# Differential attention: scores from stacked high and low parts, and a new order of the vector work

**Profiler page.** One profiled execution on the slowest core, in us unless ns is written; L12 is line 12 of the kernel. 1 busy time (PEld: TensorE's weight loads), 2 busy tenths in 40 slices (PEclk: granted clock), 3 DMA queues, 4 the chain that ended last, 5 costly groups with the idle time before them and its releaser, 6 DMA issues.

```text
span 2337.9 us, 39043 instructions
## 1 busy us (share of the span) xinstructions
PE 2293.1 (98%) x13234; PEld 1907.9 (82%) x13234; DVE 1463.5 (63%) x2476; ACT 1209.9 (52%) x2606; POOL 1197.8 (51%) x834
## 2 busy tenths in 40 slices
PE   8999999999999999999999999999999999999998
PEld 7888888888877778778898988888766998988886
DVE  5554555555667776773554666787685624667686
ACT  5343334334655556654644754544576744645453
POOL 4544344442443334433662478786422742587885
PEclk9999999999999999999999999999999999999999
DMA  5333333332432222222531224233323431233331
GB/s 191 118 102 101 96 104 109 100 100 64 140 95 91 90 67 83 85 71 77 166 122 64 91 82 133 83 113 95 91 69 104 143 101 55 91 121 96 99 109 72
DMA packets 126554, 232.82 MB, mean 100 GB/s; under 512 B 17200, under 2 KB 17456, under 8 KB 126384
## 3 DMA queue, kind: packets, MB, share of 16 engines
q1 hardware_dynamic: 123536, 220.08, 29.8%
q10 hardware_dynamic: 2848, 10.49, 1.3%
HBM read 208.48 MB, written 2.10 MB: 90 GB/s over the span
## 4 chain that ended last, share of the span: by engine, by line
PE 64%; issue 18%; POOL 9%; DVE 5%; ACT 2%; DVEq 1%; ACTq 1%; DMA 0%; POOLq 0%
PE PS L614 56%; POOL wl L573 8%; PE PS L683 3%; PE PS L671 2%; POOL w L573 2%; PE PS L678 1%; PE PS L638 1%; DVE H L2141 1%; DVEq L2022 1%; DVE work L2174 0%; DVEq L2175 0%; DVE ul L2131 0%; ACT work L1402 0%; DMA raw<-tiles_dram 0%; DVE work L2055 0%
## 5 line engine op out<-in xcount | busy, mean ns | idle before, releaser
L573 POOL TENSOR_TENSOR wl<-raw,wh 128x512 fp32r<-128x512 f32 x502 | 716.6, 1451 | 848.9 <-ACT wh L1378 457.5
L614 PE MATMUL PS<-uh,wh 128*128 128x512 f32 (+1 forms) x2088 | 761.1, 365 | 1.9 <-DVE ul L2074 0.9
L614 PE MATMUL PS<-uh,wl 128*128 128x512 f32 (+1 forms) x2088 | 747.6, 358 | 0.0
L614 PE MATMUL PS<-ul,wh 128*128 128x512 f32 (+1 forms) x2088 | 746.9, 358 | 0.0
L614 PEld LDWEIGHTS PS<-uh,wh 128*128 128x128 f32 x2088 | 396.3, 190 | 76.8 <-issue 14.8
L614 PEld LDWEIGHTS PS<-uh,wl 128*128 128x128 f32 x2088 | 396.1, 190 | 58.2
L614 PEld LDWEIGHTS PS<-ul,wh 128*128 128x128 f32 x2088 | 396.5, 190 | 54.0 <-issue 0.5
L573 POOL TENSOR_TENSOR wl<-diagonals,wh 128x512 fp32r<-128x512 f32 x212 | 295.4, 1417 | 177.2 <-ACT wh L1378 137.5
L614 PE MATMUL PS<-wh,forms 128*128 128x512 f32 x784 | 241.3, 389 | 0.0
L1378 ACT ACTIVATE wh<-raw 128x512 fp32r<-128x512 f32 x312 | 178.7, 622 | 95.8 <-PE PS L614 84.4
L1542 ACT ACTIVATE work<-PS 128x512 f32<-128x512 f32 x120 | 71.7, 598 | 297.7 <-PE PS L614 228.9
(11 more groups left out here) (278 smaller groups left out, 3512.2 us busy)
## 6 DMA issues: line engine op xcount, KB each, us to landing
raw<-tiles_dram SPq DMA_DIRECT2D x534, 256.0 KB, 2.7
diagonals<-tiles_dram SPq DMA_DIRECT2D x212, 256.0 KB, 3.0
work<-work SPq DMA_DIRECT2D x296, 64.0 KB, 2.0
gB<-post_dram ACTq DMA_DIRECT2D x8, 512.0 KB, 3.9
H<-x_dram SPq DMA_DIRECT2D x4, 512.0 KB, 5.9
H<-x_dram ACTq DMA_DIRECT2D x4, 512.0 KB, 5.2
work<-mem_dram ACTq DMA_DIRECT2D x2, 1024.0 KB, 7.2
out_dram<-H ACTq DMA_DIRECT2D x4, 512.0 KB, 2.7
```

Of the source, the lines that this page charges most:

```text
L573: nc.gpsimd.tensor_tensor(w_of(wl, slot)[:, hc], src[:, hc], w_of(wh, slot)[:, hc].bitcast(F32), ALU.subtract).then_inc(lo_ready, 1)
L614: last = nc.tensor.matmul(out, a, b, start=start and m == 0, stop=stop and m == 2, skip_group_check=goes_on)
```

**Starting point.**

- time, median of 3: 2338.8 us
- profiled execution's own time: 2339.67 us
- its span: 2337.9 us
- granted TensorE clock: 0.998 of full speed
- PE busy: 2293.1 us (98%)
- VectorE busy: 1463.5 us (63%)
- ScalarE busy: 1209.9 us (52%)
- GpSimd busy: 1197.8 us (51%)
- DMA: 100 GB/s mean
- from 645 to 885 us (the differential mixer and its neighbours): PE busy: 235.90 of 240.00 us, clock 1.00
- the same stretch: VectorE, ScalarE, GpSimd busy: 173.87, 126.87, 87.55 us

**Task.**

```python
def diff_mixer(h, w_in, lq1, lk1, lq2, lk2, subln, w_out, lambda_init):
    proj = h @ w_in
    ...
    q = rope(q, pos).reshape(B, S, DIFF_HEADS, 2, DIFF_QK_DIM)
    k = rope(k, pos).reshape(B, S, DIFF_HEADS, 2, DIFF_QK_DIM)
    ...
    def block(args):
        qblk, bi = args
        s = jnp.einsum('bqhcd,bkhcd->bchqk', qblk, k).astype(jnp.float32) * scale
        ...
        s = jnp.where(kpos[None, :] <= qpos[:, None], s, -jnp.inf)
        p = jax.nn.softmax(s, axis=-1)
        a = p[:, 0] - lam * p[:, 1]
        return jnp.einsum('bhqk,bkhd->bqhd', a.astype(v.dtype), v)
    ...
    o = rmsnorm(o, subln) * (1.0 - lambda_init)
    y = o.reshape(B, S, DIFF_WIDTH) * jax.nn.silu(gate)
    return y @ w_out
```

**Patch.** For head 0 the scores stay as they were. For heads 1 to 7, ScalarE copies the rotated queries and keys to high parts, GpSimd subtracts to get low parts, and eight DMAs lay them out as stacks over 128 partitions: the query stack of a map holds high and low parts on its two halves, the key stack holds the high parts on both halves and the low parts on both halves. A map is then two fp32r matmuls over 128 partitions, added in PSUM. On VectorE the keys' rotation of a stage moves from the stage's end to behind the maximum of unit 1; the weights of unit 1 and the maximum of unit 2 stand inside it; the weights of unit 2 come next, then norm and scaling of the former head, then the maximum of unit 3. In the diff, new buffers and semaphores are left out.

```diff
...
@@ -310,8 +316,11 @@
         dpt = H[:, :, :].rearrange("p n (h c) -> p n h c", h=2)
 
         def fraw(a): return wk(512 * (a % 2))
-        def fq(p): return wk(1024 + 512 * p)
-        def fk(p): return wk(2048 + 512 * p)
+        fq, fk = wk(1024), wk(1536)
+        first_q, first_k = wk(11264), wk(11776)
+        query_parts = work_parts[:, 2048:3072].rearrange("p (c n) -> p c n", c=2)
+        def query_stack(p, m): return w5[:, p, 512 * m:512 * m + 512]
+        def key_stack(p): return work_parts[:, 11264 + 2048 * p:13312 + 2048 * p].rearrange("p (m c n) -> p m c n", m=2, c=2)
         def fv(p): return wk(3072 + 512 * p).rearrange("p (t n) -> p t n", t=TT)
         fvt = wk(4096)
         def fgate(p): return wk(4608 + 512 * p)
@@ -522,12 +531,41 @@
                         swap_halves(draw(j), j, i * 10 + (j + 1))
             for n in range(N_D + 5, BASE["diff"] + 5):
                 load(n, n % 2)
-            with sp.Fori(0, HP) as i:
+            def stack_queries(p, parts):
+
+                sp.wait_ge(parts_lo, parts)
+                for m in range(2):
+                    for c in range(2):
+                        to = 64 * (m ^ c)
+                        sp.dma_start(query_stack(p, m)[to:to + 64, :].bitcast(F32),
+                                     query_parts[64 * m:64 * m + 64, c, :].bitcast(F32))\
+                            .then_inc(queries_stacked, 16)
+
+            def stack_keys(p, parts):
+
+                sp.wait_ge(parts_lo, parts)
+                for m in range(2):
+                    for to in (0, 64):
+                        sp.dma_start(key_stack(p)[to:to + 64, m, :, :].bitcast(F32),
+                                     key_parts[64 * m:64 * m + 64, :, :].bitcast(F32))\
+                            .then_inc(keys_stacked, 16)
+
+            def diff_loads(h, p, stacks=True):
+
                 for j in range(4):
-                    n = i * 4 + (BASE["diff"] + j + 5)
-                    load(n, (BASE["diff"] + j + 5) % 2)
+                    if stacks and j == 2:
+                        stack_queries(p, h * 2 - 1)
+                    if stacks and j == 3:
+                        stack_keys(p, h * 2)
+                    load(h * 4 + (BASE["diff"] + j + 5), (BASE["diff"] + j + 5) % 2)
                     if j < 2:
-                        swap_halves(fraw(j), j, i * 4 + (LIN["diff"] + j + 1))
+                        swap_halves(fraw(j), j, h * 4 + (LIN["diff"] + j + 1))
+
+            diff_loads(0, 0, stacks=False)
+            diff_loads(1, 1)
+            with sp.Fori(0, HP // 2 - 1) as i:
+                for p in range(2):
+                    diff_loads(i * 2 + (2 + p), p)
             def loads(first, end):
 
                 back = first - load_of(first)
@@ -592,7 +630,21 @@
                     rest(n, slot_of(n), form_source(n)[0])
 
             in_units = BASE["sw"] + 9
-            rests(N_D, BASE["x0"])
+            def low_part(parts, src, n):
+
+                pool.wait_ge(parts_hi, n)
+                nc.gpsimd.tensor_tensor(parts[:, 1, :], src, parts[:, 0, :].bitcast(F32), ALU.subtract).then_inc(parts_lo, 1)
+
+            d = BASE["diff"] + 4
+            rests(N_D, d + 3)
+            with pool.Fori(0, HP - 1) as i:
+                for j in range(4):
+                    if j == 2:
+                        low_part(query_parts, fq, i * 2 + 1)
+                    if j == 3:
+                        low_part(key_parts, fk, i * 2 + 2)
+                    rest(i * 4 + (d + 3 + j), slot_of(d + 3 + j), raw_of_tile(d + 3 + j))
+            rests(d + 3 + 4 * (HP - 1), BASE["x0"])
             rests(BASE["x0"], BASE["ff0"])
             ff_rests(0)
             rests(BASE["sw"], in_units)
@@ -930,9 +982,17 @@
 
             def diff_scores(A, p, u):
                 w = (u + 1) * P
+                if isinstance(A, int) and A == 0:
+                    scores(UNIT["diff"] + u,
+                           [(PS[:, SB0 + m, 0:w], first_q[64 * m:64 * m + 64, u * P:w],
+                             first_k[64 * m:64 * m + 64, 0:w], True, True) for m in range(2)])
+                    return
+                if u == 0:
+                    pe.wait_ge(queries_stacked, A * 64)
+                    pe.wait_ge(keys_stacked, A * 64)
                 scores(A * 4 + (UNIT["diff"] + u),
-                       [(PS[:, SB0 + m, 0:w], fq(p)[64 * m:64 * m + 64, u * P:w], fk(p)[64 * m:64 * m + 64, 0:w], True, True)
-                        for m in range(2)])
+                       [(PS[:, SB0 + m, 0:w], query_stack(p, m)[:, u * P:w], key_stack(p)[:, m, c, 0:w],
+                         c == 0, c == 1) for m in range(2) for c in range(2)])
 
             def diff_stage(L, A, par):
 
@@ -1645,6 +1705,11 @@
             def diff_pt(A, u):
                 pt(A * 4 + (UNIT["diff"] + u), fpt(u)[:, 0:(u + 1) * P], PS[:, TB0, 0:(u + 1) * P])
 
+            def high_part(parts, src, turned):
+
+                act.wait_ge(aux_taken, turned)
+                nc.scalar.activation(parts[:, 0, :], src, ACT.Copy).then_inc(parts_hi, 1)
+
             def diff_stage(L, A, par):
                 ap = 1 - par
                 former = A is not None and not (isinstance(A, int) and A == 0)
@@ -1655,6 +1720,8 @@
                         diff_exps(A - 1, par, 3)
                     n = L * 4 + (BASE["diff"] + j)
                     first = isinstance(L, int) and L == 0
+                    if j == 2 and not first:
+                        high_part(query_parts, fq, L * 3 + (AUX["diff"] + 1))
                     if not (first and j == 0):
                         split(n + 3, (slot_of(BASE["diff"]) + j + 3) % G_RING, (j + 3) % 2,
                               L * 2 + (BASE["diff"] // 2 + (j + 3) // 2 + 1), G_RING)
@@ -1674,6 +1741,8 @@
                         diff_pt(A - 1, 3)
                     if A is not None and j >= 1:
                         diff_pt(A, j - 1)
+                    if j == 2 and not first:
+                        high_part(key_parts, fk, L * 3 + (AUX["diff"] + 2))
                     if former and j == 1:
                         diff_squares(A - 1, par)
 
@@ -2194,7 +2263,7 @@
                 step()
                 sw_turned(dst)
 
-            def turn(dst, src, a, n_lin, n_swap, tmp, by_residue=False, between=None):
+            def turn(dst, src, a, n_lin, n_swap, tmp, by_residue=False, between=None, last_but_one=None):
 
                 def placed(x):
                     return x.rearrange("p (n r i) -> p n i r", n=TT, r=4) if by_residue else x
@@ -2207,6 +2276,8 @@
                     between()
                 dve.wait_ge(halves_swapped[a % 2], n_swap * 64)
                 v.tensor_tensor(placed(dst), plain(swp(a)), plain(sinT), ALU.mult)
+                if last_but_one is not None:
+                    last_but_one()
                 step()
                 v.tensor_tensor(dst, tmp, dst, ALU.subtract)
                 v.drain().then_inc(aux_taken, 1)
@@ -2385,8 +2456,10 @@
                                        ALU.mult, ALU.add)
                 v.drain().then_inc(probs_ready, 1)
 
-            def diff_rotate(L, a, par, between=None):
-                turn((fk if a else fq)(par), fraw(a), a, L * 4 + (LIN["diff"] + a + 1), L + 25, ftmp, between=between)
+            def diff_rotate(L, a, between=None, last_but_one=None):
+                to = (first_q, first_k) if isinstance(L, int) and L == 0 else (fq, fk)
+                turn(to[a], fraw(a), a, L * 4 + (LIN["diff"] + a + 1), L + 25, ftmp, between=between,
+                     last_but_one=last_but_one)
 
             def diff_values_in(A, p):
 
@@ -2405,18 +2478,17 @@
                     silu(fgate(ap), fgraw, fgexp, A * 4 + (LIN["diff"] + 4))
                     diff_max(A, 0)
                     diff_weights(A, ap, 0)
-                diff_rotate(L, 0, par)
+                diff_rotate(L, 0)
                 if A is not None:
                     diff_max(A, 1)
-                    diff_weights(A, ap, 1)
-                    if former:
-                        diff_norm(A - 1, par, between=lambda: diff_max(A, 2))
-                    else:
-                        diff_max(A, 2)
+                diff_rotate(L, 1, between=None if A is None else lambda: diff_weights(A, ap, 1),
+                            last_but_one=None if A is None else lambda: diff_max(A, 2))
+                if A is not None:
                     diff_weights(A, ap, 2)
                     if former:
+                        diff_norm(A - 1, par)
                         diff_scaled(A - 1, par)
-                diff_rotate(L, 1, par, between=None if A is None else lambda: last_max(L, A))
+                    last_max(L, A)
 
             def last_max(L, A):
```

More of the change, by code:

```diff
@@ L115, in build @@
         gB = sb("gB", [P, D])
+        with nc.sbuf_tensor("key_parts", [P, 2, S], F32R) as key_parts:
+            pass
         maskd = sb("maskd", [P, TT * 512], BF16)
@@ L193, in build @@
         cross_lo = sem("cross_lo")
```

(4 more changed lines are left out.)

**Predicted.** TensorE was taken to bound the kernel: about 20 us of waits over six stages, less 3.5 us gained on scores over seven heads, some 16 us slower. Forecast 2355 us, range 2344 to 2363.

**Effect.** Slower: a run takes 1.1% more time than it did.

The kernel with the change takes 2365.53 us (median of 4 runs, 2364.78 to 2365.91), the one before 2338.66 us beside it: 1.0113 times as long, 95% interval 1.0096 to 1.0131, so 26.9 us slower. The profiled execution took 2365.69 us.

The account below looks back on a forecast made before the run.

Parts of the forecast that it names:

- the long end of its range: Former head's norm on VectorE, in the line after unit 2's scores: predicted to take 3.2 to 4.7 us.
- the restarts: TensorE's small restarts behind plain fp32 work: gone with fp32r scores, part of a saving of over 1 us per head.
- its counter-case: Mixer: norm free of GpSimd, exponentials sooner, wait under 0.5 us per stage; ends near 2333 us; chance of faster 0.12.

**Why the prediction had the direction right and the size wrong.**

The change made the kernel 26.9 us slower (2338.7 to 2365.5 us). 2355 was forecast, with 2363 as the upper bound.

In what follows, a head's scores are made in four units, and unit 2 is the third. The former head is the one whose attention is finished in this stage: VectorE norms and scales its output, and TensorE then transposes it at the stage's end.

**The main cause.** The norm of the former head, which used to lie in the shadow of TensorE's work with the maximum of unit 2 in its middle, was put whole between the weights of unit 2 and the scaling that TensorE's output transposes wait for. TensorE works in order, so it stands still 4.3 us in each of six stages, 25.7 us in all (the mixer before had no such wait in these stages), and then runs at a lower clock. Three measurements show it. With the norm left out the changed kernel took 2333.3 us, 32 less, and TensorE waited 0.5 us in that place. With the same norm left out of the kernel before, the time did not fall (2341.9 beside 2339.9). With nothing but the norm moved there, old scores and old turn of the keys, the kernel before went to 2359.7 us with 12.5 us of waits in that place.

**The mechanism and the wait per stage.** The prediction summed the line from the end of unit 2's scores through maximum, subtraction, high part, exponentials, weights, norm and scaling to 10.9 to 12.4 us, and so a wait of 3 to 4.5 us. Measured from the end of those scores (790.26 and 0.95 us long) to 803.14, the line took 11.9 us and the wait was 4.3. The norm took the long end of its range: 796.85 to 801.6, 4.8 us, because two of its steps, 1.06 and 1.16 us instead of 0.16, coincided with GpSimd's subtractions of the weight split, as two of them had before the change. The prediction had seen this contention in the old trace, yet took "about 20 us" for six stages where the upper part of its own range, six times 4.3, is 25.7. That is 6 us of the miss.

**The step that failed: what a wait costs.** The prediction counted only the idle time. Behind each wait the granted clock fell to 0.50 of full speed, the 1.2 GHz level: the output transposes took up to 1.12 us instead of 0.44, and the tile behind them 6.3 to 7.7 us instead of 5.5. The five stages from 699.09 to 873.79 us average 34.94 us; less the 28.73 of a stage without waits (the changed kernel without the norm) and the wait of 4.28, the clock cost 1.9 us a stage, some 12 us in all. The prediction had no term for it, and without one its sum could not reach the measured time: even its longest wait, six times 4.5 less the gain of 3.5, gives 2362 us. The page of the Trainium skill "TensorE: Matmul & The Clock Gate", section "What's actually happening", names these two levels and says that idleness brings the array to the lower one. By that rule, the trace agrees, with 0.50 behind 4.3 us of idleness. The rule would have moved the forecast toward the measured time.

**The gain.** Stacked fp32r scores were put at 0.5 us per head. The scores alone gained 0.43 (2.52 us for four units instead of 2.95), as estimated; but a stage without waits is 1.23 us shorter, because a projection tile that follows fp32r scores takes 5.47 to 5.55 us where one that follows plain fp32 scores took 5.67 to 5.69, and the values' transposes behind the widest unit 0.44 instead of 0.59. Over seven heads that is 8.6 us instead of 3.5. The prediction named the restarts only in its counter-case.

**The sum, remade.** 25.7 of waits and about 12 of clock, less 8.6 of gain, is 29 against 26.9 measured. The remainder is not assigned. In the profile of the changed kernel without the norm the last output transposes start 8.8 us earlier than before the change (875.5 instead of 884.3), but the whole span is only 5.8 us shorter, so some of the saving is lost behind the mixer.

**What the stacking itself cost.** Its eight DMAs per head cost no wait in any stage; TensorE never waited for the stacks between 645 and 885 us. But it lengthened the wait for the scaling through ScalarE: the exponentials started 1.9 us after the maximum instead of 0.1, since they stood behind the keys' high part, which waits for the last subtraction of the keys' rotation. The new order without stacking waited 2.1 us a stage and took 2358.2 us. With only that high part moved behind the exponentials the changed kernel took 2360.1, and not the 2354 that 1.9 us a stage would give: the wait fell only to 3.5 us, and the keys' low part on GpSimd then stretched a third step of the norm (1.10 us). What else keeps that wait above the 2.1 us without stacks was not tested. And the norm put ahead of the weights of unit 2 took 2364.2 us: the wait went over to the transposes that need those weights, 22.9 us in six stages.

**What to carry to other kernels.**

When work is moved on an engine that is not the bottleneck, write down for each result the time at which the in-order bottleneck asks for it, and sum the new line up to it, each small step at the length it had in a trace beside the work that it will meet. Then price a wait in TensorE's queue with the slow time that follows it: here 4.3 us of idleness cost about 6.2, and 2.1 us cost between 2.1 and 3.8. A saving in matmuls (8.6 us here) is small beside one recurring wait, so it should be tried first without the reordering that it was packed with, or with the long scalar chain left in its old shadow. No run here has the stacks with the old order; the nearest is the changed kernel with the norm left out, which gained 6.6 us on the kernel before.

**What the runs showed of the hardware.**

- A wait of 2.06 us in a stretch that was otherwise busy could already be followed by a lower granted clock (new order, old scores): 0.68 over the next 0.86 us, 0.79 over the tile behind it, which took 6.92 us instead of 5.5. But of six such waits, 2.1 us each, the first two were followed by 1.00, with 5.48 us for the tile behind the second. In the changed kernel too the cost differs between equal waits: the tile behind a 4.3 us wait took 6.32 us once and 7.74 us the next time.
- A VectorE step on 128x4 values takes 0.16 us, but 1.05 to 1.19 us if it meets a GpSimd subtraction of 128x512; each GpSimd subtraction that fell on the norm stretched one step, two in the changed kernel, three with the norm ahead of the weights and three with the keys' high part behind the exponentials. The page of the Trainium skill "SBUF — State Buffer", section "Who interferes with whom", says that the two engines share a pair of ports, and that where a VectorE instruction has two inputs in SBUF or runs in a two-port mode, the later one is blocked for the other's whole instruction, not slowed. By that rule, the trace agrees where it can be read: with the norm ahead of the weights, the step from 795.07 us ends at 796.21, and the subtraction begun at 794.89 ends at 796.19. That step has two inputs; in which mode the one-input steps ran, no trace shows.
- Plain fp32 scores cost more than their own time here: a tile of 24 fp32r matmuls behind them took 0.13 to 0.2 us longer than the same tile behind stacked fp32r scores (5.67 to 5.69 us instead of 5.47 to 5.55). The two also differ in the partitions that they use, 64 and 128, and no run separates this from the type.
